# Input rows requested between the second and the third adaLN chunk of a block, on eight cores of one Trainium2 chip

## The chip, the cores and the metric

The kernel runs on all 8 cores of one Trainium2 chip, each with its own queues, TensorE (matmul), VectorE, ScalarE, GpSimd and a sync engine that here does nothing but request transfers. Every core computes 128 of the 1024 prompt rows and 8 of the 64 sample rows and needs nothing from the others while it runs. The time is that of the slowest core, in microseconds (us). The profile is that of core 2, the slowest in the execution that was recorded.

## The reference

One step of a one-layer encoder. Two groups of sequences, prompt (1024 rows) and sample (64 rows), share the weights, and each row has 2048 features:

```python
mod = silu(c) @ w_ada + b_ada
shift, scale, gate = split(mod, 3)
h = x * (1 + scale) + shift
qa, ka, va, ga, qb, kb, vb, gb, qi, ki, wi = split(h @ w_in)
oa = sliding_window_attention(qa, ka, va)       # 16 heads, window of 128
ob = top_k_attention(qb, kb, vb, qi, wi, ki)    # 16 heads, 256 keys picked by an indexer
y = concat(oa * silu(ga), ob * silu(gb)) @ w_out
out = layer_norm(alpha * x + gate * y)
```

Keys, values and indexer keys are outputs too. For the top-k attention every core needs the keys of all 1024 prompt rows, so each core projects all rows to keys and values, and only its own rows to queries and gates.

## The kernel before

**The first stage** computes `shift` and `scale` and projects the rows to keys, values and indexer queries. It is cut along the 2048 input features into eight blocks p = 0 to 7 (`NP`), each of two slices of 128 features (`PK`). A block needs

- four adaLN chunks ("ada", `ADA_PER`), 128 x 2048 floats each: the columns of `w_ada` for the 256 features of the block;
- the weights "first", 128 x 2192 floats: keys, values, indexer;
- its input rows `x_t`, 128 x 2192 floats: two slices of 1096 rows each.

Work of block p on the engines: TensorE multiplies the adaLN chunks (L984, `mod_step`) while it still does block p-1, a third of them after each of that block's units 0, 1 and 2, and turns the result after unit 3 (`mod_turn`). VectorE copies it (L693) and makes `shift` and `1 + scale` of it in L704 and L706 (`mod_columns`). ScalarE first copies the two slices of "first" rounded (L455, `hi_of`), then applies shift and scale to the rows in place, six instructions (L464, `modulate`). It does so in the order of its program: `hi_of` of a block stands ahead of `modulate` of that block. GpSimd makes the remainders of the weights (L618, `lo_of`, one a slice) and then copies the core's own rows (L629, `keep_rows`). VectorE splits the modulated rows into a rounded part (L716) and a remainder (L718), one slice after unit 7 and one after unit 10 of block p-1 (`split_h`). TensorE then multiplies block p: first the own sample rows (L1027), then 14 units of 6 matmuls each (L1011 to L1013), and VectorE adds each unit to what is kept (L731).

**Transfers.** The sync engine requests them one after the other, and waits where it has to, so a request stands behind all those in front of it. Weights go into a ring of six slots (`RING`): a chunk is requested when the chunk six places ahead has been used (`load_chunk`). For an adaLN chunk "used" means TensorE has multiplied it (`ada_used`), for "first" that the remainders are made and the own sample rows are multiplied (`lo_ready`, `first_used`). The rows have two buffers of their own: `load_x(p)` waits, from p = 2 on, until the rows of block p-2 are split (`h_split`) and the own ones kept (`h_kept`). The list `CHUNKS` gives the order of the weights: for each block four "ada" and then "first", and after block 7 the 48 tiles of the query, gate and output weights with 16 gate chunks. `load_x(0)` follows the fourth "ada" chunk of block 0; for the others, `load_x(i)` follows "first" of the same block. After the last one come the constants (L427 before, L425 in the changed kernel).

**The later stages.** When the last unit of block 7 is kept, ScalarE stores the keys and values (L482 is the first of these stores). TensorE then computes the indexer's logits between the first tiles; VectorE finds the top-k of the own rows, with MAX8 (L873) and MATCH_REPLACE8 (L875) in turn; and attention, output projection and layer norm follow.

Of the kernel before, what the change touches and what calls it, by code (L numbers as in the profile page):

```python
# [71 lines left out]
ADA_PER = KT // ADA_K  # L72
# [9 lines left out]
def ada_until(n):  # L82

    return sum(c[0] in ("ada", "gate") for c in CHUNKS[:n + 1])
# [70 lines left out]
def build(nc, ctx, io, outs):  # L155
# [22 lines left out]
    def cols(ap, n):  # L178
        return ap.rearrange("p (k n) -> p k n", n=n)
# [201 lines left out]
    @block.sync  # L381
    def _(sp):
        sp.dma_start(c_t, io["c_t"]).then_inc(c_loaded, 16)
        for dst, name in ((relb, "rel_bias"), (onehot, "onehot"), (onehot_s, "onehot_s")):
            sp.dma_start(dst, io[name]).then_inc(line_loaded, 16)

        def load_chunk(n):
            kind, i = CHUNKS[n]
            if n >= RING:

                before, m = CHUNKS[n - RING]
                if before in ("ada", "gate"):
                    sp.wait_ge(ada_used, ada_until(n - RING))
                elif before == "first":
                    sp.wait_ge(lo_ready, PK * (m + 1))
                    sp.wait_ge(first_used, m + 1)
                else:
                    sp.wait_ge(tile_done, m + 1)
            src = io[{"ada": "w_ada_first", "first": "w_first", "tile": "w_tiles", "gate": "w_ada_gate"}[kind]][i]
            sp.dma_start(ring[n % RING][:, 0:src.shape[1]], src).then_inc(ring_loaded[n % RING], 16)  # L400

        def load_x(p):
            if p >= 2:

                sp.wait_ge(h_split, PK * (p - 1))
                sp.wait_ge(h_kept, PK * (p - 1))
            sp.dma_start(xs[p % 2], cols(io["x_t"][p], XC)).then_inc(x_loaded[p % 2], 16)

        def load_sample_tabs(heads):

            sp.wait_ge(lines_stored, 16 * 4)
            for g, n, first, dst in ((1, SKEYS, 0, tab_sb), (0, SKEYS_A, A_FROM, tab_sa)):
                for h in heads:
                    sp.dma_start(dst[OWN_S * h:OWN_S * h + OWN_S, :],
                                 bass.AP(lines_s_d.tensor, (HEADS * g + h) * LINE_S + first, [[1, OWN_S], [1, n]])).then_inc(tabs_s_loaded, 16)

        for n, (kind, i) in enumerate(CHUNKS):
            load_chunk(n)
            if (kind, i) == ("ada", ADA_PER - 1):
                load_x(0)  # L420
            if kind == "first" and i:
                load_x(i)
            if kind == "first" and i == NP - 1:

                sp.wait_ge(lines_stored, 16 * 4)  # L425
                for dst, name in ((consts, "consts"), (ktb_s[:, 0:PAST], "cache_bk_t"), (kta_s[:, 0:WIN], "cache_ak_t"), (adm, "adm")):
                    sp.dma_start(dst, io[name]).then_inc(more_loaded, 16)  # L427
            if kind == "tile" and i < NT and i % 4 == 0:
                load_sample_tabs(range(i // 2, i // 2 + 2))
        for n in (0, 3, 2, 1):  # L430

            a, b = Y_PARTS[n]
            sp.wait_ge(y_ready[n], 1)
            sp.dma_start(outs["y_t"][:, ROWS * a:ROWS * b].rearrange("p (k n) -> p k n", n=ROWS), y[:, a:b, 0:ROWS]).then_inc(y_stored, 16)
        sp.wait_ge(y_stored, 16 * len(Y_PARTS))
        sp.wait_ge(kv_stored, 64)
# [175 lines left out]
    def _(pool):  # L612
# [36 lines left out]
        for i, (kind, _) in enumerate(ITEMS):  # L649
            if i and i - 1 + TAB_PAIRS < HP:  # L650
                mask_tab(i - 1 + TAB_PAIRS)
            n = {"a": 256, "s": SKEYS, "b": PROMPT}[kind]
            for w in range(2):
                if w == 0 or kind == "b":
                    pool.wait_ge(rden_ready, PART_AT[i] + w + 1)
                a, m = (w * 257, n) if kind == "a" else (w * SKEYS, (SKEYS, SKEYS_A)[w]) if kind == "s" else (0, n)
                v = slot(i, w if kind == "b" else 0)[:, a:a + m]
                ins = pool.tensor_scalar(v, v, stat[:, i, 4 + w:5 + w], 1.0, ALU.mult, ALU.mult)  # L658
                if w == 1 or kind == "b":
                    ins.then_inc(normed, 1)  # L660
            if i == HP // 2:
                pool.wait_ge(ends_loaded, 16 * 2)
                pool.tensor_scalar(alpha_x, alpha_x, ALPHA, 1.0, ALU.mult, ALU.mult).then_inc(x_scaled, 1)
# [732 lines left out]
```

## Time and profile before

| what | us |
|---|---|
| median of the two timed runs (506.53, 508.94) | 507.74 |
| the profiled execution | 504.68 |
| its span, first to last instruction, core 2 | 502.9 |
| spans of the eight cores | 499.2 to 502.9 |
| busy in the span: TensorE matmul | 439.1 (87%) |
| TensorE weight load | 367.7 (73%) |
| VectorE | 293.9 (58%) |
| ScalarE | 139.5 (28%) |
| GpSimd | 112.6 (22%) |
| 16 DMA engines, queue of the sync engine | 72.9% of their span, 122.15 MB |

The busy time of an engine is an average over stages that have different limits. TensorE's busy time is modelled, and at 87% it does not say that TensorE is the limit everywhere. The page also cuts the span into 40 slices of 12.6 us, each with its data rate. An idle engine is listed with what released it: "<-DMA kept<-in_w_first" behind an instruction says that it had waited until that transfer landed. "kept", "rows_plain", "weights_rounded" and the like are the memory regions of the program; `in_x_t` are the input rows, `in_w_first` and `in_w_ada_first` the weights of the first stage.

### The profile page before, as it was taken

The page shows a single profiled execution, that of the slowest core. Times are in us where ns is not written, and L with a number is a line of the kernel's source. Part 1 is how long each engine was busy: PE and PEld are TensorE (multiplying, and loading weights), DVE is VectorE, ACT ScalarE, POOL GpSimd, SP SyncE. Part 2 cuts the span into 40 slices and gives each one's busy share as a digit, 9 for nine tenths or more (in the row PEclk, how much of TensorE's full clock was granted, in tenths as well). Part 3 has the DMA queues.
Part 4 walks back from the last instruction along what each step waited for, and adds up shares of the span by engine and source line. Part 5 has one row for each costly group of instructions (what it writes and reads, how often), then busy time and mean ns, then how long its engine had stood idle before and what let it go on. Part 6 is the DMA issues. An engine that isn't in the chain of part 4 may idle for free.

```text
span 502.9 us, 10050 instructions; the slowest of 8 cores (499.2 to 502.9 us)
## 1 busy us (share of the span) xinstructions
PE 439.1 (87%) x4235; PEld 367.7 (73%) x4235; DVE 293.9 (58%) x566; ACT 139.5 (28%) x273; POOL 112.6 (22%) x105
## 2 busy tenths in 40 slices
PE   5429889799899896999999998999789999999960
PEld 1218788597687894599999997997455558999950
DVE  4054684664655851699999999965344442222245
ACT  1042242141240302522213311214563554101012
POOL 0053252251440513000011110210132131003634
PEclk9999999899799998999999999799899999999995
DMA  8999999999999984275999999497319999399202
GB/s 186 323 333 337 330 334 327 336 334 331 340 333 333 342 292 117 83 244 188 325 293 316 285 266 252 103 306 230 101 41 298 303 329 338 135 328 355 108 0 89
DMA packets 25180, 128.78 MB, mean 256 GB/s; under 512 B 2992, under 2 KB 10112, under 8 KB 10672
## 3 DMA queue, kind: packets, MB, share of 16 engines
q1 hardware_dynamic: 19616, 122.15, 72.9%
q10 hardware_dynamic: 5520, 6.00, 6.2%
q8 instruction: 33, 0.54, 0.4%
q14 instruction: 11, 0.09, 0.1%
HBM read 126.48 MB, written 1.66 MB: 255 GB/s over the span
## 4 chain that ended last, share of the span: by engine, by line
PE 48%; DVE 29%; DMA 13%; issue 3%; ACT 3%; POOL 1%; ACTq 1%; SPq 1%; POOLq 0%; DVEq 0%
DMA rows_plain<-in_x_t 13%; PE psum L1121 12%; DVE kept L873 9%; DVE rows_plain L875 9%; PE psum L1111 6%; PE psum L984 4%; PE psum L1189 4%; PE psum L1011 3%; PE psum L1215 3%; PE psum L1129 3%; PE psum L1162 3%; DVE rows_rounded L718 3%; PE psum L1012 2%; PE psum L1013 2%; DVE rows_rounded L716 2%
## 5 line engine op out<-in xcount | busy, mean ns | idle before, releaser
L1111 PEld LDWEIGHTS psum<-kept 128*128 128x128 f32 x1024 | 123.3, 193 | 7.9 <-issue 7.1
L1111 PE MATMUL psum<-kept 128*128 128x136 f32 x1024 | 127.2, 284 | 0.0
L1011 PE MATMUL psum<-weights_rounded,rows_rounded 128*128 128x320 f32 (+3 forms) x224 | 73.1, 326 | 17.3 <-DVE rows_rounded L718 6.9
L658 POOL TENSOR_SCALAR weights_plain<-weights_plain,kept 128x256 f32<-128x256 f32 (+3 forms) x34 | 26.6, 790 | 189.7 <-DVE kept L843 129.4
L1012 PE MATMUL psum<-weights_rounded,rows_rounded 128*128 128x320 f32 (+3 forms) x224 | 68.9, 307 | 0.0
L1013 PE MATMUL psum<-weights_rounded,rows_rounded 128*128 128x320 f32 (+3 forms) x224 | 68.7, 307 | 0.0
L731 DVE TENSOR_TENSOR kept<-kept,psum 128x320 f32<-128x320 f32 (+3 forms) x98 | 42.4, 457 | 41.5 <-PE psum L1013 41.2
L1011 PEld LDWEIGHTS psum<-weights_rounded,rows_rounded 128*128 128x128 f32 (+1 forms) x224 | 41.9, 187 | 26.4 <-issue 11.1
L618 POOL TENSOR_TENSOR weights_rounded<-kept,weights_rounded 128x1096 fp32r<-128x1096 f32 x16 | 41.9, 2642 | 85.3 <-ACT weights_rounded L455 85.3
L1121 PE MATMUL psum<-scoring_plain,kept 128*128 128x136 f32 x512 | 60.5, 279 | 0.0
L1121 PEld LDWEIGHTS psum<-scoring_plain,kept 128*128 128x128 f32 x512 | 59.7, 190 | 0.3 <-issue 0.3
L873 DVE MAX8 kept<-rows_plain 128x8 f32<-128x1024 f32 (+1 forms) x50 | 52.9, 1058 | 1.4
L875 DVE MATCH_REPLACE8 rows_plain<-kept,rows_plain 128x1024 f32<-128x1024 f32 (+1 forms) x50 | 52.0, 1041 | 0.0
L984 PE MATMUL psum<-kept 128*2 128x128 f32 x1024 | 39.0, 307 | 4.6 <-DMA kept<-in_w_ada_first 4.6
L1013 PEld LDWEIGHTS psum<-weights_rounded,rows_rounded 128*128 128x128 f32 (+1 forms) x224 | 42.0, 188 | 0.2
L1012 PEld LDWEIGHTS psum<-weights_rounded,rows_rounded 128*128 128x128 f32 (+1 forms) x224 | 42.0, 187 | 0.2
L455 ACT ACTIVATE weights_rounded<-kept 128x1096 fp32r<-128x1096 f32 x16 | 17.0, 1111 | 87.0 <-DMA kept<-in_w_first 87.0
L464 ACT ACTIVATE rows_plain<-rows_plain,kept 128x896 f32<-128x896 f32 (+2 forms) x48 | 28.9, 680 | 33.7 <-DMA rows_plain<-in_x_t 26.6
L984 PEld LDWEIGHTS psum<-kept 128*2 128x2 f32 x1024 | 26.4, 93 | 14.8 <-DMA kept<-in_w_ada_first 6.3
L558 ACT ACTIVATE weights_plain<-psum 128x512 f32<-128x512 f32 x42 | 23.6, 596 | 48.6 <-PE psum L1189 41.5
L547 ACT ACTIVATE weights_plain<-weights_plain,kept 128x257 f32<-128x257 f32 (+3 forms) x34 | 27.5, 812 | 33.8 <-DVE kept L817 33.3
L914 DVE SCALAR_TENSOR_TENSOR rows_plain<-psum,kept,scoring_plain 128x8 f32<-128x8 f32 (+1 forms) x32 | 7.7, 283 | 36.3 <-PE psum L1121 36.3
(171 smaller groups left out, 441.1 us busy)
## 6 DMA issues: line engine op xcount, KB each, us to landing
kept<-in_w_tiles SPq DMA_DIRECT2D x48, 1024.0 KB, 9.8
kept<-in_w_ada_first SPq DMA_DIRECT2D x32, 1024.0 KB, 15.8
kept<-in_w_ada_gate SPq DMA_DIRECT2D x16, 1024.0 KB, 9.2
rows_plain<-in_x_t SPq DMA_DIRECT2D x8, 1096.0 KB, 22.7
kept<-in_w_first SPq DMA_DIRECT2D x8, 1096.0 KB, 20.4
weights_plain<-bias_lines ACTq DMA_DIRECT2D x16, 256.0 KB, 5.8
scoring_plain<-in_x_rows ACTq DMA_DIRECT2D x1, 1088.0 KB, 11.0
out_y_t<-rows_plain SPq DMA_DIRECT2D x4, 272.0 KB, 2.9
```

The lines of the kernel that those rows point to most:

```text
L464: ins = act.activation(x[:, i, a:b], x[:, i, a:b], ACT.Identity, bias=m[:, i, w:w + 1], scale=m[:, PK + i, w:w + 1])
L547: ins = act.activation(v, v, ACT.Exp, scale=-1.0, bias=stat[:, i, w:w + 1], accum_out=stat[:, i, 2 + w:3 + w])
L618: pool.tensor_tensor(w_lo[v % SS], raw, w_hi[v % SS].bitcast(F32), ALU.subtract).then_inc(lo_ready, 1)
L731: dve.tensor_tensor(dst, dst, src, ALU.add).then_inc(kv_read, 1)
L873: dve.max(top, sc).then_inc(step, 1)
L875: dve.match_replace(sc, top, sc, TAKEN).then_inc(step, 1)
L984: ins = pe.matmul(bank(6 + p % 2)[32 * j:32 * j + 2, 0:P], c_t[:, 2 * k:2 * k + 2], w[:, P * j:P * j + P], start=(k == 0), stop=(k == KT - ...
L1011: pe.matmul(Z, hi, w_hi[f][:, c:c + n], start=(i == 0), stop=False)
L1012: pe.matmul(Z, hi, w_lo[f][:, c:c + n], start=False, stop=False)
L1013: ins = pe.matmul(Z, lo, w_hi[f][:, c:c + n], start=False, stop=(i == PK - 1))
L1111: ins = pe.matmul(bank(t % 2)[:, 0:ROWS], w[:, P * k:P * k + P], h_rows[:, k, :], start=(k == 0), stop=(k == KT - 1))
L1121: ins = pe.matmul(out_psum(t)[:, 0:ROWS], w[:, P * k:P * k + P], mixed[:, k, :], start=(k == 0), stop=(k == KT - 1))
```

## The change

The rows of a block are requested between its second and third adaLN chunk, for all eight blocks alike:

```diff
         for n, (kind, i) in enumerate(CHUNKS):
             load_chunk(n)
-            if (kind, i) == ("ada", ADA_PER - 1):
-                load_x(0)
-            if kind == "first" and i:
-                load_x(i)
+            if kind == "ada" and i % ADA_PER == ADA_PER // 2 - 1:
+                load_x(i // ADA_PER)
             if kind == "first" and i == NP - 1:
```

`load_x` itself, with its waits, stays as it is, and so do `CHUNKS` and the programs of all other engines. Only the sync engine's queue has another order. At the start of its program, from the first adaLN chunk through block 1, it held before:

```order
L400 DMA kept<-in_w_ada_first 128x2048 x4
L407 DMA rows_plain<-in_x_t 128x2192
L400 DMA kept<-in_w_first 128x2192
L400 DMA kept<-in_w_ada_first 128x2048
L400 DMA kept<-in_w_ada_first 128x2048 [waits ada_used] x3
L400 DMA kept<-in_w_first 128x2192 [waits ada_used]
L407 DMA rows_plain<-in_x_t 128x2192
```

and in the changed kernel, over the same two blocks:

```order
L400 DMA kept<-in_w_ada_first 128x2048 x2
L407 DMA rows_plain<-in_x_t 128x2192
L400 DMA kept<-in_w_ada_first 128x2048 x2
L400 DMA kept<-in_w_first 128x2192
L400 DMA kept<-in_w_ada_first 128x2048
L400 DMA kept<-in_w_ada_first 128x2048 [waits ada_used]
L407 DMA rows_plain<-in_x_t 128x2192
L400 DMA kept<-in_w_ada_first 128x2048 [waits ada_used] x2
L400 DMA kept<-in_w_first 128x2192 [waits ada_used]
```

The rows of block 0 have moved ahead of two adaLN chunks, those of block 1 ahead of two adaLN chunks and of "first". At the end of the stage, the same queue for block 7 and what follows it, before:

```order
L400 DMA kept<-in_w_ada_first 128x2048 [waits first_used,lo_ready]
L400 DMA kept<-in_w_ada_first 128x2048 [waits ada_used] x3
L400 DMA kept<-in_w_first 128x2192 [waits ada_used]
L407 DMA rows_plain<-in_x_t 128x2192 [waits h_kept,h_split]
L427 DMA kept<-in_consts 128x1985 [waits lines_stored]
```

and in the changed kernel:

```order
L400 DMA kept<-in_w_ada_first 128x2048 [waits first_used,lo_ready]
L400 DMA kept<-in_w_ada_first 128x2048 [waits ada_used]
L407 DMA rows_plain<-in_x_t 128x2192 [waits h_kept,h_split]
L400 DMA kept<-in_w_ada_first 128x2048 [waits ada_used] x2
L400 DMA kept<-in_w_first 128x2192 [waits ada_used]
L425 DMA kept<-in_consts 128x1985 [waits lines_stored]
```

The last transfer of the stage was the input rows of block 7 and is now the weights "first" of block 7. The wait on `h_kept` and `h_split` has moved with the rows.

## Rows read from the trace of the kernel before

**Rows 1.** The page, span in 40 slices: data rate of each, core 2.

```profile
GB/s 186 323 333 337 330 334 327 336 334 331 340 333 333 342 292 117 83 244 188 325 293 316 285 266 252 103 306 230 101 41 298 303 329 338 135 328 355 108 0 89
```

**Rows 2.** Table of stretches: from:to, length, busy time of each engine, clock, DMA.

```profile
core 2: us, PE busy (x) PEld busy (x) DVE busy (x) ACT busy (x) POOL busy (x), PEclk, DMA share, GB/s
155.00:174.00 19.00, 17.56 (x232) 15.50 (x233) 13.14 (x24) 5.74 (x8) 6.63 (x4) 0.99 0.99 335
...
187.00:212.00 25.00, 20.35 (x106) 12.52 (x106) 10.46 (x18) 9.21 (x15) 4.23 (x4) 0.93 0.39 112
212.00:312.00 100.00, 99.80 (x863) 94.02 (x861) 96.52 (x148) 24.18 (x73) 7.96 (x12) 1.00 0.87 268
```

**Rows 3.** Order of time, ScalarE, core 2: start, length, instruction, idle before, releaser.

```profile
83.68 2.13 ACT L455 ACTIVATE weights_rounded<-kept 128x1096 fp32r<-128x1096 f32 x2 [12.36 <-DMA kept<-in_w_first]
86.85 3.61 ACT L464 ACTIVATE rows_plain<-rows_plain,kept 128x896 f32<-128x896 f32 x6 [1.04 <-DMA rows_plain<-in_x_t]
...
123.21 2.13 ACT L455 ACTIVATE weights_rounded<-kept 128x1096 fp32r<-128x1096 f32 x2 [12.62 <-DMA kept<-in_w_first]
...
143.33 2.13 ACT L455 ACTIVATE weights_rounded<-kept 128x1096 fp32r<-128x1096 f32 x2 [12.52 <-DMA kept<-in_w_first]
...
162.20 2.13 ACT L455 ACTIVATE weights_rounded<-kept 128x1096 fp32r<-128x1096 f32 x2 [11.34 <-DMA kept<-in_w_first]
166.07 3.61 ACT L464 ACTIVATE rows_plain<-rows_plain,kept 128x896 f32<-128x896 f32 x6 [1.75 <-DVE kept L706]
```

**Rows 4.** DMA issues by line: size of one, median us to landing.

```profile
rows_plain<-in_x_t SPq DMA_DIRECT2D x8, 1096.0 KB, 22.7
```

**Rows 5.** Chain of waits, core 2: request of X(3) and X(5), us to landing.

```profile
64.20 22.62 DMA rows_plain<-in_x_t
...
104.42 22.75 DMA rows_plain<-in_x_t
```

**Rows 6.** Order of time, GpSimd, core 2: both remainders, of blocks 3 and 7.

```profile
84.88 5.15 POOL L618 TENSOR_TENSOR weights_rounded<-kept,weights_rounded 128x1096 fp32r<-128x1096 f32 x2 [12.82 <-ACT weights_rounded L455]
...
163.40 5.08 POOL L618 TENSOR_TENSOR weights_rounded<-kept,weights_rounded 128x1096 fp32r<-128x1096 f32 x2 [11.38 <-ACT weights_rounded L455]
```

**Rows 7.** Order of time, VectorE, core 2: a cast, L706, the last subtraction.

```profile
88.74 2.12 DVE L716 CAST rows_rounded<-rows_plain 128x1096 fp32r<-128x1096 f32 x1 [1.36 <-ACT rows_plain L464]
...
163.78 2.19 DVE L706 TENSOR_SCALAR kept<-kept 128x4 f32<-128x4 f32 x1
...
172.12 1.30 DVE L718 TENSOR_TENSOR rows_rounded<-rows_plain,rows_rounded 128x1096 fp32r<-128x1096 f32 x1
```

**Rows 8.** Order of time, TensorE, core 2: last adaLN products, start of block 7.

```profile
160.80 1.27 PE L984 MATMUL psum<-kept 128*2 128x128 f32 x40
...
173.48 0.42 PE L1011 MATMUL psum<-weights_rounded,rows_rounded 128*128 128x320 f32 x1 [1.11 <-DVE rows_rounded L718]
```

**Rows 9.** Order of time, sync engine's requests for block 7, core 2.

```profile
134.44 9.20 SPq L400 DMA_DIRECT2D kept<-in_w_ada_first  x4
...
144.62 0.63 SPq L407 DMA_DIRECT2D rows_plain<-in_x_t  x1
```

**Rows 10.** Order of time, ScalarE and VectorE, core 6 and then core 2.

```profile
184.19 0.36 ACTq L482 DMA_DIRECT2D out_kvb<-kept  x1
...
213.87 1.23 DVE L873 MAX8 kept<-rows_plain 128x8 f32<-128x1024 f32 x1
...
187.27 0.36 ACTq L482 DMA_DIRECT2D out_kvb<-kept  x1
...
216.66 1.23 DVE L873 MAX8 kept<-rows_plain 128x8 f32<-128x1024 f32 x1
```

**Rows 11.** Order of time, core 0: ScalarE takes up F(7); VectorE's L706 and L718.

```profile
161.33 2.13 ACT L455 ACTIVATE weights_rounded<-kept 128x1096 fp32r<-128x1096 f32 x2 [12.64 <-DMA kept<-in_w_first]
...
165.50 2.11 DVE L706 TENSOR_SCALAR kept<-kept 128x4 f32<-128x4 f32 x1
...
173.39 1.30 DVE L718 TENSOR_TENSOR rows_rounded<-rows_plain,rows_rounded 128x1096 fp32r<-128x1096 f32 x1
```

## Prediction, made before the changed kernel was run

> **What bounds the kernel now.** I read the page first, for the data rate over the span, then the table of stretches to see what limits which stage, then the order of time on ScalarE, GpSimd, VectorE and TensorE at the seams between the blocks. The change touches the first stage alone, in which eight blocks p = 0 to 7 are projected to keys and values. I write A for an adaLN chunk (four a block), F(p) for the key and value weights of block p, X(p) for its input rows.
>
> From the second slice to the fourteenth, up to about 175 us, the core takes in 323 to 342 GB/s; in the late part of that stretch the DMA share is 0.99, while TensorE, VectorE, ScalarE and GpSimd all have idle time [rows 1, 2]. So this stage runs at the pace at which bytes come in. ScalarE shows the beat: it takes up F(3) at 83.68 us and F(7) at 162.20 us, each time released by the landing [rows 3]. Four periods in 78.52 us are 19.6 us each.
>
> What does one X take of this stream? By size, 1096 KB = 1,122,304 bytes [rows 4] at the 335 GB/s of the table [rows 2] is 3.35 us. By the landings, X(3) is requested at 64.20 us and lands 22.62 us later, at 86.82; X(5) at 104.42 + 22.75 = 127.17 [rows 5]. F, requested just ahead of each, is taken up at 83.68 and 123.21 [rows 3], so X lands 3.14 and 3.96 us behind F. All this shows two things: transfers land in the order of their requests (had F and X shared the engines evenly, they would have landed together), and an X behind an F costs 3.1 to 4.0 us of stream, 3.4 as the value taken.
>
> What happens between the landing of F(p) and the first matmul of block p? ScalarE rounds the weights (2.13 us), GpSimd makes their two remainders, ScalarE modulates the rows, VectorE splits them. In block 7, F lands at 162.20; GpSimd works from 163.40 to 168.48 [rows 6]; VectorE's small addition L706 is issued at 163.78 and over at 165.97, modulation runs from 166.07 [rows 3], the last subtraction L718 ends at 173.42 [rows 7], and TensorE, which waited for it, starts block 7 at 173.48 [rows 8]. That is F + 11.3 us. In block 3 it is X that modulation waits for, until 86.85 [rows 3]; the cast behind it lasts 2.12 us and is over at 90.86, F + 7.2, where GpSimd's remainders end at F + 6.35 [rows 6, 7]. **X landing up to 4 us behind F costs nothing now: rounding, L706 and the remainders cover it.** F is what the tail starts from.
>
> **The change part by part.** It adds and removes no instruction, no byte and no wait; 8 requests move on the sync engine's queue. X(0) goes from behind the fourth A to behind the second, X(1) to X(7) from behind F to behind the second A, ahead of two A and F.
>
> *The request.* For p of 2 and up it waits until block p-2 is split and its rows are kept. The second A of block p, in front of it, waits until TensorE has used the first A of block p-1, and in program order TensorE does so after the first unit of block p-2, which itself has waited for the same split and the same kept rows. So the moved wait is always over when the queue comes to it: cost 0, nothing queues up behind it. X(7), requested at 144.62 us now, will go out in the middle of the group of four A that begins at 134.44 [rows 9].
>
> *The landings.* The first two A of each block keep their place in the stream. X(p) of the blocks from 1 on lands three transfers earlier, some 10 us. The third A, the fourth A and F(p) land one X later: **+3.4 us, between 3.1 and 4.0**. It does not add up over the blocks, since each transfer gives way to one X at most: F(7) takes the place that X(7) had. (F(0) keeps its place, since X(0) was ahead of it before.)
>
> *The tail behind F(7).* With X long there, modulation could start at the end of rounding, F + 2.13, instead of F + 3.87. But it waits for L706 besides, and that hangs on the fourth A, which stands directly before F then as now, and on TensorE's units of block 6, which move with F(6). So L706 is issued at F(7) + 1.6 and ends at F + 3.8, as now: gain 0. In blocks like block 3 modulation starts 1.0 us earlier, and its first half (half of 3.61 us) is over at F + 3.95; by then the second remainder has run since F + 3.8 (two of some 2.6 us from F + 1.2), and the cast, which now ends 0.8 us after that remainder, ends there again: gain 0 to 0.1. I take the tail as unchanged, 11.3 us.
>
> *What covers the rest.* Is the later fourth A a new wait for TensorE? Its last products with block 7's A start at 160.80 us [rows 8]; the fourth A lands one F before F(7), at 162.20 - 3.35 = 158.85, so 1.95 us early. A, F and TensorE's block move by the same 3.4 us, so it stays early. Does the stream run dry when TensorE asks 3.4 us later? The group that begins at 134.44 us finds everything up to X(6) still outstanding, which lands at 143.33 + 3.4 = 146.7 [rows 3, 9], 12.3 us of work. That shrinks to 8.9 us; none is lost. Were it to shrink below zero, each microsecond would cost one in every block. Block 0's own delay, at most 3.4 us, is covered because block 1 waits for F(1) anyway.
>
> *Behind the stage.* From 187 to 212 us the DMA share is 0.39, and from 212 to 312 us VectorE is busy for 96.5 of 100 us with the top-k [rows 2]. Nothing there comes at a fixed time that could absorb a delay. The cores bear it out: ScalarE's L482 marks the end of the stage, 184.19 us on core 6 and 187.27 on core 2; the first MAX8 of the top-k starts at 213.87 and 216.66 us, 29.7 and 29.4 later [rows 10]. A stage ending 3.08 us later passes on 2.79 us, so between 0.9 and all; I take all.
>
> *The sum.* +3.4 (F(7)'s place) + 0 (request) + 0 (tail) + 0 (A) = +3.4 us. The profiled execution took 504.68 us, of which the span is 502.9, and becomes 508.1. The median of the two timed runs, 507.74 (506.53 and 508.94), is 3.1 us above it; on that scale, on which I predict, it is 511.1 us. That is 0.7% more, less than the 2% that a measurement of this kernel can tell from no change.
>
> **A page against the rows.** L706 handles four columns, lasts 2.19 us in block 7 and ends where the first of GpSimd's two remainders does [rows 6, 7]. By the Trainium skill, page "SBUF — State Buffer", section "Who interferes with whom", VectorE and GpSimd share one pair of ports under an exclusive lock held for a whole instruction. The trace agrees, with this 2.19 us and the 2.12 us of the cast; by that rule a cast at F + 3.95 finds the lock taken and the sum stays +3.4, and without it the sum would be that of rival 2.
>
> **The rivals.**
>
> *1. L706 misses its gap (0.13).* On core 0, L706 of block 7 is issued at 165.50 us, F + 4.2, when the first remainder is over, ends at 167.61 with the second, and the last subtraction ends at 174.69, F + 13.4 [rows 11]. If the slowest core is hit so, which it is not now, the sum is 3.4 + 2.1 = +5.5 us: 513.2. It decides at L706 issued later than F + 3.8; it stands at F + 1.6 on core 2, and both move together, which speaks against it.
>
> *2. The cast gets in before the second remainder (0.09).* It needs modulation at F + 2.13 and 0.15 us of luck. Everything behind it, subtraction and the second pair included, would come up to 2.1 us earlier: +3.4 - 2.1 = +1.3 us, 509.0. L706 at F + 3.8 in block 7 speaks against it. Even so F's delay outweighs what X gains.
>
> *3. Not slower (0.11): F(7) does not land later.* The chain of waits runs through X(3) and X(5) [rows 5], as if X were what the blocks wait for. If outstanding transfers shared the engines instead of landing in order, F would land as it does and X earlier: 507.7 us, with rival 2's gain on top 505.6. It decides at F(7) taken up before 163.5 us. Against it stand the 3.14 and 3.96 us above. The Trainium skill, page "DMA: Bandwidth & Descriptors", section "Queues, rings and completion order", says that completions of one issuing engine are not first in, first out; these landings show no mixing of that size.
>
> *4. Slower by over 2% (0.02): the stream runs dry at each seam.* It needs TensorE's requests over 12 us late, and I find 3.4. With the queue empty for 1.4 us in each of seven periods it would be 9.8 us more than the sum's 3.4, or 521 us.
>
> **How the numbers follow.** The forecast has 0.65, the rivals 0.13, 0.09, 0.11 and 0.02. The forecast's own spread is 3.1 to 4.0 us from the landings, and some 2 us to either side from the executions, which lie between 504.68 and 508.94 us. Range 506.5 to 514.0 us: the low end takes in most of rival 3, the high end rival 1. Faster by over 2% (below 497.6 us) 0.01, slower by over 2% (above 517.9) 0.02, between them 0.97.
>
> **What would show it.** ScalarE's L464 is never released by X from block 1 on. F(7) is taken up near 165.6 us, 3.4 later, with the period still 19.6 us. TensorE's block 7 starts near 176.9 us, still F + 11.3; L482 comes near 190.7 and MAX8 near 220.1. I am wrong if F(7) stands still, if the tail is nearer 9 us, if the period changes, or if the 3.4 us at L482 are gone by the end.

## The result, and the profile after

| what | before | after |
|---|---|---|
| median, us | 506.33 (33 runs) | 508.38 (34 runs) |
| mean core span, us | 501.7 | 504.0 |
| profiled execution, us | 504.68 | 510.41 |
| its span; the eight cores | 502.9; 499.2 to 502.9 | 508.6; 502.1 to 508.6 |

The ratio of the times is 1.0039, with a 95% interval of 1.0023 to 1.0055: the changed kernel is 2.0 us slower (1.2 to 2.8), a small loss but one that is clear of noise. "Mean core" is the mean span of all eight cores: of the changed kernel over these runs, of the kernel before over 30 runs that stood beside e9 to e12 below, since core spans of the 33 runs above are not on record. It differs by 2.35 us, with a standard error of 0.2. On some chips one die, or both, stood at a lower granted clock in many runs (0.88 to 0.92 against about 0.95) and took some 20 us longer, so the times of the experiments leave such cores out, while the landmarks of the first stage, where these cores do not stand out, keep them.

In the changed kernel the lines below the edit stand two lower: L453 rounds the weights, L462 modulates, L704 is the small addition, L714 the cast, L716 the subtraction, L480 the first store of keys.

ScalarE in order of time, core 6, the slowest one (start, length, instruction, idle before and releaser), answers to [rows 3]:

```profile
48.41 2.13 ACT L453 ACTIVATE weights_rounded<-kept 128x1096 fp32r<-128x1096 f32 x2 [15.61 <-DMA kept<-in_w_first]
...
90.38 3.62 ACT L462 ACTIVATE rows_plain<-rows_plain,kept 128x896 f32<-128x896 f32 x6 [1.79 <-DVE kept L704]
...
146.07 2.13 ACT L453 ACTIVATE weights_rounded<-kept 128x1096 fp32r<-128x1096 f32 x2 [14.85 <-DMA kept<-in_w_first]
...
165.92 2.13 ACT L453 ACTIVATE weights_rounded<-kept 128x1096 fp32r<-128x1096 f32 x2 [14.21 <-DMA kept<-in_w_first]
167.95 3.60 ACT L462 ACTIVATE rows_plain<-rows_plain,kept 128x896 f32<-128x896 f32 x6
...
192.06 0.37 ACTq L480 DMA_DIRECT2D out_kvb<-kept  x1
```

F is still what each block waits for, and X never is: in block 3 modulation waits for L704, where it waited for X before; in block 7 it waits for nothing. So X did come early, and won nothing.

The sync engine's requests for block 7, core 6, answer to [rows 9]:

```profile
137.23 3.26 SPq L400 DMA_DIRECT2D kept<-in_w_ada_first  x2
140.59 0.47 SPq L407 DMA_DIRECT2D rows_plain<-in_x_t  x1
142.22 2.40 SPq L400 DMA_DIRECT2D kept<-in_w_ada_first  x2
145.16 0.33 SPq L400 DMA_DIRECT2D kept<-in_w_first  x1
```

X(7) goes out as soon as the second A is out; its own wait holds nothing up.

GpSimd and VectorE behind F(7), core 6, in order of time, answer to [rows 6, 7]:

```profile
167.12 5.07 POOL L616 TENSOR_TENSOR weights_rounded<-kept,weights_rounded 128x1096 fp32r<-128x1096 f32 x2 [12.61 <-ACT weights_rounded L453]
```

```profile
166.27 0.17 DVE L704 TENSOR_SCALAR kept<-kept 128x4 f32<-128x4 f32 x1
169.83 2.94 DVE L714 CAST rows_rounded<-rows_plain 128x1096 fp32r<-128x1096 f32 x1
...
175.08 0.72 DVE L714 CAST rows_rounded<-rows_plain 128x1096 fp32r<-128x1096 f32 x1
175.84 1.30 DVE L716 TENSOR_TENSOR rows_rounded<-rows_plain,rows_rounded 128x1096 fp32r<-128x1096 f32 x1
```

Modulation began early enough that the first cast is issued at 169.83, F + 3.9. It takes 2.94 us and ends 0.6 us behind GpSimd's remainders (167.12 + 5.07 = 172.19); the second one, with GpSimd quiet, takes 0.72 us. The remainders cover whatever X gained, and the last subtraction ends at 177.14, F + 11.2. (By the Trainium skill, page "SBUF — State Buffer", section "Who interferes with whom", VectorE and GpSimd share a pair of ports, and whichever holds it keeps the other out for its whole instruction; these two lengths agree.)

TensorE at the start of block 7, core 6, answers to [rows 8]:

```profile
174.55 0.39 PE L1009 MATMUL psum<-weights_rounded,rows_rounded 128*128 128x260 f32 x1 [1.54 <-DVE kept L729]
175.46 0.63 PE L1025 MATMUL psum<-kept 128*8 128x130 f32 x16
177.19 0.63 PE L1009 MATMUL psum<-weights_rounded,rows_rounded 128*128 128x320 f32 x1 [1.10 <-DVE rows_rounded L716]
177.62 0.47 PE L1010 MATMUL psum<-weights_rounded,rows_rounded 128*128 128x320 f32 x1
```

The page's issue row has X at 15.1 us from request to landing, where [rows 4] had 22.7: the core no longer waits behind F for it.

```profile
rows_plain<-in_x_t SPq DMA_DIRECT2D x8, 1096.0 KB, 15.1
```

One pair of profiles is not enough for 2 us. The table has four landmarks of the first stage, as means over the eight cores of each profile: ScalarE takes up F(1) and F(7), the last subtraction before block 7 ends, ScalarE stores the first keys.

| profile | F(1) | F(7) | split | store | F(7) to split | split to store |
|---|---|---|---|---|---|---|
| before | 43.85 | 161.29 | 173.08 | 185.79 | 11.78 | 12.71 |
| before, again (e5) | 43.84 | 162.53 | 174.06 | 186.73 | 11.52 | 12.67 |
| after | 47.29 | 165.43 | 176.65 | 189.80 | 11.22 | 13.14 |
| after, again (e1) | 46.82 | 163.19 | 174.61 | 187.12 | 11.42 | 12.51 |
| after, again (e9) | 47.26 | 165.24 | 176.61 | 189.46 | 11.37 | 12.85 |

F(1) moves by 3.3 us (47.12 against 43.85) and hardly scatters. F(7) moves by 2.7, the split by 2.4, the store by 2.5, and these scatter by 1 to 2.7 us from one profile of a kernel to the next. Over all profiles that have either order (four with the order of before, seven with X ahead of F; e6 to e8, e10, e14 and e15 below are among them) F(1) moves by 3.5, F(7) by 3.0, the split and the store by 2.9 us, the last three with a standard error of 0.4 to 0.5. From the store to the first MAX8 it is 29.5 and 29.7 us before and 29.4 to 29.8 after, and from the store to the end of the span 315.0 us in both (standard error 0.4 and 0.3), so the later stages pass the delay on.

### The profile page after: what moved, and what is told of

It is laid out like the page before. It is cut to its first block, busy times and chain, and to the rows that moved or that the text cites. A ratio compares the mean times of both kernels' runs of the same rounds, so it can differ in the third digit from the quotient of the medians.

```text
span 508.6 us, 10050 instructions; the slowest of 8 cores (502.1 to 508.6 us)
## 1 busy us (share of the span) xinstructions
PE 439.5 (86%) x4235; PEld 368.4 (72%) x4235; DVE 297.5 (58%) x566; ACT 138.9 (27%) x273; POOL 115.1 (23%) x105
## 4 chain that ended last, share of the span: by engine, by line
PE 54%; DVE 31%; issue 4%; DMA 4%; ACT 2%; POOL 2%; ACTq 1%; SPq 1%; POOLq 0%; DVEq 0%
PE psum L1119 12%; DVE kept L871 9%; DVE rows_plain L873 9%; PE psum L1109 6%; PE psum L982 6%; PE psum L1009 5%; DVE rows_rounded L714 4%; PE psum L1011 4%; PE psum L1010 4%; DMA kept<-in_w_ada_first 4%; PE psum L1187 3%; DVE rows_rounded L716 3%; PE psum L1213 3%; PE psum L1127 3%; PE psum L1160 3%
## 5 line engine op out<-in xcount | busy, mean ns | idle before, releaser
L1009 PE MATMUL psum<-weights_rounded,rows_rounded 128*128 128x320 f32 (+3 forms) x224 | 73.6, 329 | 19.6 <-DVE rows_rounded L716 6.9
L982 PE MATMUL psum<-kept 128*2 128x128 f32 x1024 | 37.5, 297 | 8.8 <-DMA kept<-in_w_ada_first 7.5
L453 ACT ACTIVATE weights_rounded<-kept 128x1096 fp32r<-128x1096 f32 x16 | 17.0, 1111 | 95.5 <-DMA kept<-in_w_first 95.5
L462 ACT ACTIVATE rows_plain<-rows_plain,kept 128x896 f32<-128x896 f32 (+2 forms) x48 | 28.8, 679 | 27.6 <-DVE kept L704 27.6
## 6 DMA issues: line engine op xcount, KB each, us to landing
rows_plain<-in_x_t SPq DMA_DIRECT2D x8, 1096.0 KB, 15.1
```

What stands on the lines that cost most here:

```text
L462: ins = act.activation(x[:, i, a:b], x[:, i, a:b], ACT.Identity, bias=m[:, i, w:w + 1], scale=m[:, PK + i, w:w + 1])
L982: ins = pe.matmul(bank(6 + p % 2)[32 * j:32 * j + 2, 0:P], c_t[:, 2 * k:2 * k + 2], w[:, P * j:P * j + P], start=(k == 0), stop=(k == KT - ...
L1009: pe.matmul(Z, hi, w_hi[f][:, c:c + n], start=(i == 0), stop=False)
```

## The experiments

The times below are mean spans of undisturbed pairs of cores, against those of the kernel before on the same chip, with their standard error. Stage landmarks are means over eight cores of one profile, read as in the table above.

**The two kernels again (e1, e5, e9).** Nothing edited.

> The changed kernel as it is, once more, for a second profile of all eight cores and for the yardstick of the other runs. In its first profile ScalarE takes up F(7) (weights of block 7) at 165.4 us on the mean of eight cores, 4.1 us later than in the profile of before, and the stage ends 4.0 us later, but the timed ratio is only 1.0039 (2.0 us). Theory 1 (place in the stream, all of it passed on): F(7) near 165 us again and a ratio nearer 1.007, the 1.0039 being chance. Theory 2 (place in the stream, but the kernel before loses something at this seam that the changed one does not): F(7) near 165 us and a ratio of 1.003 to 1.005 again. Rival (the profile of before was a quick one): stage end near 189 us, and the profile of before is the odd one.

> The kernel before as it is, for a second profile of its first stage. In its first profile the last subtraction of block 7 comes F(7) + 11.2 us on six cores and F(7) + 13.3 on two (L706 issued 3.9 and 4.2 us behind F(7), between GpSimd's two remainders). Theory 2 (this seam costs the kernel before something that it does not cost the changed one): again one to three cores at F(7) + 13.3. Rival: that was chance, none or all as in the changed kernel (none of 16 cores in two profiles). Ratio 1.000.

> The changed kernel a third time, beside the others of this group, to see whether its 2.0 us are smaller than the 3.2 us that the variant with the rows directly ahead of F showed on undisturbed cores. Theory (F's place is all, and the two are one and the same): undisturbed cores 2.5 to 3.3 us over before, F(1) near 47.2 us as in both, F(7) 164 to 165. Rival (rows three transfers early are better than one early): 2.0 us again.

After: +2.0 ± 0.6 us (e1) and +2.7 ± 0.25 (e9, ratio 1.0040, 1.0012 to 1.0068). Before: +0.2 ± 0.4 (e5). The result repeats, and 3.4 us lies over two standard errors above each of the three mean-core figures of the changed kernel (2.35, 2.0 and 2.7); by its ratio, e9 alone would just allow it.

**Only X(7) early (e2, e11, e18).** The other seven stay where they were.

```diff
-            if kind == "first" and i:
+            if kind == "first" and 0 < i < NP - 1:
                 load_x(i)
+            if (kind, i) == ("ada", (NP - 1) * ADA_PER + 1):
+                load_x(NP - 1)
```

> Only the input rows of block 7 are requested early, between its second and third adaLN chunk; the others stay behind F as before. Theory (the place of F(7) in the stream decides, each earlier block is hidden): F(7) is taken up some 3.4 us later than before, F(1) to F(6) as before (F(1) near 43.9 us), the ratio is that of the whole change, 1.003 to 1.005. Rival (the cost is gathered at every seam): a seventh of it, ratio 1.000 to 1.001.

> Only the rows of block 7 early, once more, for the seam. In its first profile F(7) comes 22.4 us behind F(6) instead of 19.4, TensorE waits longer before block 7, and the 14 units of block 7 take 13.5 us on the mean core instead of 12.7: on six of eight cores TensorE begins them at its lower clock. Theory (a late F(7) behind an F(6) that is not late lets TensorE's clock fall at the seam): the units take over 13.2 us on the mean again, and the kernel is 3.5 us or more over before, more than the whole change. Rival (chance): 12.7 us and 2 to 3 us over before.

+3.5 ± 0.5 us (e2), +4.0 ± 0.4 (e11, ratio 1.0081, 1.0049 to 1.0113), +2.9 ± 0.6 (e18). One X moved costs more than eight moved. That nothing adds up over the blocks is shown. But the cost isn't F(7)'s alone: F(7) comes at 163.73, 165.01 and 164.08, the tail is 11.2 us on every core, and split to store takes 13.51, 14.16 and 13.33 us instead of 12.7.

**X(0) to X(6) early, X(7) left behind F(7) (e3).**

```diff
-            if (kind, i) == ("ada", ADA_PER - 1):
-                load_x(0)
-            if kind == "first" and i:
+            if kind == "ada" and i % ADA_PER == ADA_PER // 2 - 1 and i // ADA_PER < NP - 1:
+                load_x(i // ADA_PER)
+            if (kind, i) == ("first", NP - 1):
                 load_x(i)
```

> The input rows of blocks 0 to 6 are requested early, those of block 7 stay behind F(7), the last transfer of the stage as before. Theory (place of F(7)): F(1) to F(6) are taken up some 3.4 us later, F(7) where it was before (161 to 162 us), ratio 0.999 to 1.001. Rival (cost at every seam): ratio 1.003, with F(7) late.

+1.2 ± 0.4 us. F(1) moves by 3.0 us. F(7), with the same bytes ahead of it as before, comes at 159.78 us, 2.1 earlier than on the mean of the two profiles of before, and the seam takes that back: F(7) to split is 13.3 to 14.7 us on all eight cores (mean 13.56), so the split ends at 173.34 and the store comes at 185.66, about as before. ScalarE, then VectorE, core 0:

```profile
158.62 2.12 ACT L455 ACTIVATE weights_rounded<-kept 128x1096 fp32r<-128x1096 f32 x2 [7.86 <-DMA kept<-in_w_first]
164.98 3.61 ACT L464 ACTIVATE rows_plain<-rows_plain,kept 128x896 f32<-128x896 f32 x6 [4.24 <-DVE kept L706]
```

```profile
163.49 0.16 DVE L704 TENSOR_TENSOR kept<-psum,kept 128x8 f32<-128x8 f32 x1
163.69 1.20 DVE L706 TENSOR_SCALAR kept<-kept 128x4 f32<-128x4 f32 x1
```

Modulation starts at F(7) + 6.4 and waits for L706. I took this for rival 1 (L706 kept out by GpSimd) and for the cause of what the changed kernel gives back, and tried to take L706 away.

**Without L706 (e7, e8, e14, e15, and e12 with e3's order).** The 1 is added once to the scale columns of the bias, at VectorE's start (the wait for the bias moves with it; the wait lines are not shown):

```diff
-            dve.tensor_tensor(mod[p % 2], src, b, ALU.add).then_inc(mod_added, 1)
-            dve.wait_ge(mod_added, p + 1)
-            dve.tensor_scalar(mod[p % 2][:, PK:, :], mod[p % 2][:, PK:, :], 1.0, None, ALU.add).then_inc(mod_ready, 1)
+            dve.tensor_tensor(mod[p % 2], src, b, ALU.add).then_inc(mod_ready, 1)
...
+        scale_bias = b_col.rearrange("p (q j) -> p q j", j=4)[:, :, 2:4]
+        dve.tensor_scalar(scale_bias, scale_bias, 1.0, None, ALU.add).then_inc(mod_added, 1)
```

> The kernel before without L706: the 1 of 1 + scale is added once to the bias columns at the start, so nothing small on VectorE has to wait for GpSimd's remainders at a seam. Theory 2: every core starts block 7 at F(7) + 11.2 us, the cores at F(7) + 13.3 are gone, and the kernel gains some 0.5 us on the mean core, ratio 0.998 to 1.000. Rival (L706 has no part in it): the cores at F(7) + 13.3 stay, ratio 1.000.

> The changed kernel without L706 in the same way. At the seam before block 7 it never missed the gap, so removing L706 gives it nothing. Theory 2 (the cost of the later F(7) is partly given back only because the kernel before misses its gap on some cores): ratio to before 1.004 to 1.006, and against the kernel before without L706 it is 3 us or more slower, the whole of F(7)'s delay. Rival (the give-back has another cause): it is 2 us slower than the kernel before without L706.

> Rows of blocks 0 to 6 early, those of block 7 behind F(7), and L706 taken away (its 1 is added to the bias columns once at the start). With L706, all eight cores had it 3.9 us or more behind F(7) and started block 7 at F(7) + 13.3 to 14.7. Theory (L706 caught behind GpSimd's second remainder costs 2.1 us at the seam): without it F(7) + 11.3 to 12.2 on all cores, and the stage ends 1.5 us or so earlier for the same F(7), the time at or just below before's (-1 to 0 us on undisturbed cores). Rival (F(7) close behind F(6) costs whatever L706 does): F(7) + 13.3 stays, 1.2 us over before as with L706.

> The kernel before without L706 on a chip that is hopefully undisturbed, for the time of the slowest core. Theory (the slowest core of the kernel before is often one that missed the gap): gap between the slowest and the mean core below the 3.4 us measured for before, ratio 0.997 to 0.999. Rival: ratio 1.000.

> The changed kernel without L706 beside it. Theory (only the misses of the kernel before make the slowest core's 2.0 us smaller than the mean core's 2.7): ratio 1.003 to 1.005 to before, and 2.7 us or more over the kernel before without L706. Rival: 2.0 us over it.

Order of before: +0.2 ± 0.4 and +0.15 ± 0.6 us. Changed order: +3.3 ± 0.4 and +2.5 ± 0.5. So without L706 the change costs 3.1 and 2.35 us: more than with it in one pair, the same in the other. L706 itself is worth nothing that can be told, and one core each of e14 and e15 still has a tail over 13 us (13.5 and 13.1). And e12, e3's order without L706, costs +1.4 ± 0.3 (ratio 1.0034, 1.0010 to 1.0057) with a tail of 13.72 us: modulation starts earlier than in e3, at F(7) + 4.0 to 6.2, but the split does not end earlier. So my reading of e3 was half of it. What else holds the tail shows on core 2 of e12, ScalarE, TensorE and VectorE in order of time:

```profile
161.07 2.12 ACT L455 ACTIVATE weights_rounded<-kept 128x1096 fp32r<-128x1096 f32 x2 [7.75 <-DMA kept<-in_w_first]
167.16 3.61 ACT L464 ACTIVATE rows_plain<-rows_plain,kept 128x896 f32<-128x896 f32 x6 [3.96 <-DVE kept L702]
```

```profile
158.22 0.41 PE L1011 MATMUL psum<-weights_rounded,rows_rounded 128*128 128x320 f32 x1 [0.59 <-DVE rows_rounded L714]
...
164.09 1.27 PE L984 MATMUL psum<-kept 128*2 128x128 f32 x40
...
166.30 0.27 PE L992 MATMUL psum<-kept 128*128 128x128 f32 x1
```

```profile
166.90 0.16 DVE L702 TENSOR_TENSOR kept<-psum,kept 128x8 f32<-128x8 f32 x1
...
170.16 0.49 DVE L727 TENSOR_TENSOR kept<-kept,psum 128x320 f32<-128x320 f32 x1 [0.40 <-PE psum L1013]
170.56 0.72 DVE L712 CAST rows_rounded<-rows_plain 128x1096 fp32r<-128x1096 f32 x1
...
174.35 1.30 DVE L714 TENSOR_TENSOR rows_rounded<-rows_plain,rows_rounded 128x1096 fp32r<-128x1096 f32 x1
```

TensorE starts block 6 at 158.22; its last adaLN products for block 7 and the turn stand behind units 2 and 3 of that block; L702 follows at 166.90 and modulation at 167.16, 8.9 us behind the start of block 6. Its first half is over 1.8 us later, yet the cast L712 starts only at 170.56: in VectorE's program it stands behind the addition of unit 7 of block 6 (L727 at 170.16), 12.3 us behind the start of that block. The last subtraction ends at 175.65, 17.4 us behind the start of block 6. F(7) is not in this chain at all.

On all eight cores of e12 the cast comes 1.5 us behind the first half of modulation, on five the splits of blocks 6 and 7 end 17.4 or 17.5 us apart, and no two splits before blocks 2 to 7 are closer in any of the profiles. With block 6 starting at F + 11.3, block 7 can't start before F(6) + 28.7. As long as F(7) comes 19.6 us behind F(6) that is F(7) + 9.1, and hidden behind the 11.3. In e3 and e12 neither X(6) nor X(7) lies between F(6) and F(7), the distance is about 16 us (19.6 less one X), and it is about F(7) + 12.7, and later where block 6 itself starts late. In e3 both hold the tail: on six of eight cores the cast follows at once (0.03 to 0.06 us) on the modulation that L706 had kept waiting, and on the other two on unit 7; without L706 unit 7 stands close behind.

The timed loss of both kernels, 1.2 and 1.4 us, is not seen in their stages, whose stores come at 185.66 and 186.92 against 185.79 and 186.73 in the two profiles of before; that stays open.

An F that comes early lengthens the tail on single cores of the two plain kernels too. In their five profiles there are 240 seams before blocks 2 to 7; in 8 of them the tail is 13.3 us or more, and these are the 8 where L706 is issued at F + 3.9 or later, each with an F at most 18.9 us behind the last (the steady period is 19.6). In all 8 the cast follows modulation at once, so here L706 does hold the tail. So rival 1's point of decision was right, and what pushes a core over it is an F that comes early behind the one before. In seven more seams, all of the changed kernel, the tail is 12.0 to 12.2 us and the cast stands behind unit 7.

**The constants ahead of F(7) (e4).** The constants (992.5 KB, a little less than an X), not X(7), push F(7) back; X(7) stays behind F(7). The request is taken out of its old place behind X(7), which the cut does not show.

```diff
         for n, (kind, i) in enumerate(CHUNKS):
+            if (kind, i) == ("first", NP - 1):
+                sp.dma_start(consts, io["consts"]).then_inc(more_loaded, 16)
             load_chunk(n)
```

> The kernel before with one change: the constants (992 KB, 3.0 us of the stream at 335 GB/s) are requested ahead of F(7) instead of behind X(7). No byte more. A dose of delay for F(7) that has nothing to do with the input rows. Theory 1 (a later F(7) is passed on whole): F(7) and the end of the stage 3.0 us later, ratio 1.006. Theory 2 (part of the delay of F(7) is given back at the seam, whatever causes it): ratio 1.003 to 1.004. Rival (the changed kernel's cost comes from the moved rows themselves, not from F's place): ratio 1.000.

+3.1 ± 0.5 us, about that of X(7) alone, with no X earlier. F(7) comes at 163.56, the tail is 11.2 us although modulation waits for X(7) until F + 3.2 to 4.0, and split to store takes 13.97 us. The cost of moving X(7) is the cost of anything of its size ahead of F(7), and X(7) behind F(7) costs the tail nothing.

**X right ahead of F (e6, e10).** `load_x(p)` after the fourth A.

> The input rows of every block are requested directly ahead of F, behind the fourth adaLN chunk: F loses the same 3.4 us of the stream, but the rows are early by one transfer and not by three. Theory (F's place and the seam behind it are all): F(7), the tail and the time as in the changed kernel, ratio 1.003 to 1.005. Rival (how early the rows are, or the third and fourth adaLN chunk behind them, matters): another time than the changed kernel's, by over 1 us.

> The variant with the rows directly ahead of F once more. Theory (same as the changed kernel): within 0.7 us of it on undisturbed cores. Rival: 1.2 us slower again.

+3.2 ± 0.4 and +2.35 ± 0.25 us (e10: ratio 1.0039, 1.0017 to 1.0060), like the changed kernel. How early X comes makes no difference that these runs can tell; that it stands ahead of F does.

**Keeping TensorE busy before block 7 (e13, e16, e17, with e18 as control).** Why does block 7 itself take longer when only X(7) is moved? In e11 TensorE waits for 2.8 to 4.2 us in the 8 us before it (mean 3.5), twice as long as in the kernel before (0.6 to 2.4, mean 1.4). These kernels add unused small matmuls there: e13 to e2's kernel, 20 ahead of the last unit of block 6 and 8 ahead of block 7, e16 to e7's kernel, 8 and 8. The cut is that of e13:

```diff
+            if p == NP - 1:
+                warm(8)
...
+                if (p, u) == (NP - 2, NU - 1):
+                    warm(20)
```

> Only the rows of block 7 early (as in the two runs that were slower than the whole change), and TensorE kept busy through its waits at the seam before block 7 with 20 + 8 small matmuls whose results are not used. Theory (a wait of 3.3 to 4.2 us at this seam drops TensorE's clock, and block 7's 14 units take 13.5 to 14.2 us instead of 12.3): the units take 12.3 us on nearly all cores, F(7) stays at 164 to 165 us, and the kernel is some 1.5 us quicker than without the small matmuls, ratio 1.004 to 1.006 instead of 1.008. Rival (the clock has another cause): units of 13.5 us or more again, ratio 1.008.

> The kernel before without L706 and with 8 + 8 small matmuls in TensorE's waits at the seam before block 7: a candidate for quicker than both. Theory: every core starts block 7 at F(7) + 11.2 and runs its units in 12.3 us, stage end 0.8 us earlier on the mean core and more on the slowest, ratio 0.996 to 0.999. Rival (the small matmuls themselves delay block 7, or other seams decide): ratio 1.000 or above.

+5.3 ± 0.5 us (e13) and +1.1 ± 0.5 (e16): mis-sized. In e13 the group of 20 took 4.8 us, and TensorE came to block 7 2.1 to 4.7 us late; in e16 it was 0.9 to 3.1 us. Neither time tells anything about the clock, but the traces do: on all 16 cores the products of block 7 with 320 columns run at full speed (0.31 us, the first some 0.40). With 9 and 3:

> As e13 (only X(7) moved, small unused matmuls in TensorE's two waits before block 7), but with 9 and 3 of them instead of 20 and 8, since in e13 each took 0.23 us and they overran the waits by some 3 us. Now they take 2.1 and 0.7 us, inside the waits of 3 us that only X(7) leaves. If the granted clock after the wait is what makes block 7 long: first matmuls of block 7 at 0.31 us instead of 0.47, the stretch from the last subtraction to the first store of keys 12.3 to 12.8 us instead of 13.5 to 14.2, the mean core 1.0 to 1.8 us under that of e18. If the length comes from something else (memory traffic behind F(7), the products themselves): 13.5 us or more as before, the time of e18.

> The kernel of e2 and e11 again, as the control of e17 on the same chip: 3.0 to 4.0 us over the kernel before on the mean core, 13.5 to 14.2 us from the last subtraction to the first store of keys, with the first matmuls of block 7 at 0.47 us on most cores.

+1.7 ± 0.5 us with the matmuls and +2.9 ± 0.6 without: by the times alone this difference, 1.1 ± 0.8, is not clear of noise. The stage shows more. From split to store it is 12.40 us on the mean of e17's cores against 13.33 in e18 and 14.16 in e11. TensorE's table of stretches over block 7 (length, busy, granted clock, DMA share), one core of e11 and the same of e17:

```profile
core 2: us, PE busy (x), PEclk, DMA share, GB/s
176.00:190.00 14.00, 13.05 (x73) 0.76 0.74 253
```

```profile
core 2: us, PE busy (x), PEclk, DMA share, GB/s
176.00:190.00 14.00, 10.78 (x81) 1.00 0.72 244
```

All eight cores of e17 have 1.00; of e11 seven lie between 0.76 and 0.90 and one at 1.00. TensorE at the seam, core 0 of e11 and then core 2 of e17 (L1036 are the added matmuls, L1013 the units):

```profile
173.22 0.58 PE L1013 MATMUL psum<-weights_rounded,rows_rounded 128*128 128x260 f32 x1 [2.76 <-DVE kept L733]
...
176.29 0.47 PE L1014 MATMUL psum<-weights_rounded,rows_rounded 128*128 128x320 f32 x1
```

```profile
168.21 2.25 PE L1036 MATMUL psum<-kept 128*128 128x136 f32 x18
170.80 0.39 PE L1013 MATMUL psum<-weights_rounded,rows_rounded 128*128 128x260 f32 x1 [0.34 <-DVE kept L733]
...
173.69 0.31 PE L1014 MATMUL psum<-weights_rounded,rows_rounded 128*128 128x320 f32 x1
```

After the wait the same matmul takes 0.47 us instead of 0.31, the lower of the two levels (1.2 GHz), for part of block 7; with the wait filled it never does. So in e2, e11 and e18 the granted clock costs 0.9 to 1.8 us (13.33 to 14.16, less 12.40). The kernel before pays a part of that too (12.69 on its two profiles), so it makes 0.6 to 1.5 us of what they lose against it.

In the changed kernel with all X moved, F(6) to F(7) is 19.5 us on the mean of three profiles (22.7 with X(7) alone, 19.2 before). In the first of them the waits are 1.1 to 2.8 us, and three of eight cores get the lower clock. The table of stretches, cores 4, 5 and 6:

```profile
core 4: us, PE busy (x), PEclk, DMA share, GB/s
176.00:190.00 14.00, 13.19 (x96) 1.00 0.73 253
core 5: us, PE busy (x), PEclk, DMA share, GB/s
176.00:190.00 14.00, 12.99 (x75) 0.77 0.72 250
core 6: us, PE busy (x), PEclk, DMA share, GB/s
176.00:190.00 14.00, 12.90 (x77) 0.76 0.75 244
```

Cores 5 and 6 are the two slowest of that execution, with spans of 507.9 and 508.6 us, where the other six end at 504.8 or earlier. In the kernel before two of eight cores had it in each profile, mostly for a shorter time (0.96 and 0.98 over the same stretch; 0.99 and 0.88 in e5). Over all profiles block 7 has it on 4 of 16 cores before, on 7 of 24 after and on 21 of 24 with X(7) alone.

No version beats both kernels: e7 and e14 equal the kernel before. The filling matmuls in the kernel before, with 9 and 3 of them, were not run; the lower clock costs its block 7 about 0.4 us on the mean core (12.69 less 12.3) and some 1.5 us on 4 of 16 cores, so there is little to gain on the mean, and what the slowest core would gain is open.

## Why the prediction was right and where it was wrong

- **The order of landings: right.** F(1) moves by 3.3 us, within 3.1 to 4.0. Rival 3 (shared engines, F stands still) is out. The Trainium skill, page "DMA: Bandwidth & Descriptors", section "Queues, rings and completion order", says that completions are not first in, first out; in none of these profiles did an A, F or X, all of 1.0 to 1.1 MB, land out of order. In e4, too, X(7) landed 3.2 to 4.0 us behind F(7).
- **F(7) later by one X, not by seven: right in kind.** e2 shows that one X alone costs no less than all.
- **F(7)'s size, +3.4 us: too large, and this is the step that failed.** It moved by 2.7 us in the profiles of the two kernels, by 3.0 ± 0.4 over all profiles of either order. With profiles of one kernel 1.2 to 2.2 us apart at F(7) this may be the 3.3 of F(1) or less; the times give 2.35 us on the mean core.
- **The request, the fourth A, the stream running dry: right, nothing each.** From F(1) to F(7) the period is 19.4 to 19.7 us on the mean, in the two profiles of before 19.6 and 19.8. Rival 4 is out.
- **The tail "F + 11.3, gain 0": right for the core that was read, wrong as a constant.** X early gains nothing, since the remainders hold the cast until the same moment; rival 2 was not seen before block 7. But the tail depends on the distance to the F before. With F early it grows to 13.4 us, as rival 1 had it, and a second chain, through unit 7 of the block before, which the prediction did not have, gives the same or more. In the kernel before 3 of 16 cores stood there before block 7, after 0 of 24 (longest 12.0); the mean went from 11.65 to 11.34, so 0.3 us came back here.
- **Block 7's own length was not a term of the sum, and should have been.** It is 12.3 us at full clock and up to 15 where the clock falls. Over the five profiles it came out nearly even (12.69 before, 12.84 after), but it weighs on which core is slowest, and it is 13.67 us with X(7) alone, which makes that dearer than all eight.
- **Passed on whole: right** (29.4 to 29.8 us from store to MAX8, 315.0 from store to the end of the span in both kernels).
- **The sum: +3.4 forecast, +2.0 measured** (1.2 to 2.8), below even the low end of 3.1. The mis-sized term is F(7)'s place with the seam behind it: 2.7 us at F(7) and 2.4 at the split (3.0 and 2.9 over all profiles), where 3.4 stood for both. The rest, from 2.35 on the mean core to 2.0 on the slowest, is within the errors of both; it may be those 3 slow cores of before. The kernels without L706 don't settle it, so this stays open. So does why F(7) in e3 and e12 comes 1.6 us earlier than before on their mean, with the same bytes ahead of it.
- **The absolute time: 511.1 against 508.38.** Half of that miss is the two timed runs: their median was 507.74, that of 33 runs 506.33.
- **"2% is what a measurement can tell": wrong.** The interval is 0.16% to either side, and it shows a loss where I forecast a time that can't be told from no change. A sum of 0.7% with no part of the other sign was reason enough to forecast a small loss outright.

## What to carry to other kernels

In a stage that runs at the pace of its transfers, what counts is the place in the stream of the transfer that the longest chain of work hangs on: anything moved ahead of it delays it by its own size, once, and anything that lands while that chain still works is free where it is. Price a seam between blocks not as a constant behind the last landing, but as the latest of the chains that end there, one from this landing and one from the start of the block before, and look at every instruction that an engine's program puts ahead of the step. And after any change that makes TensorE's waits longer, read its granted clock in the stretch behind the wait, on every core.

## What the runs showed of the hardware that I had not expected

- Waits of TensorE of about 3 us in all, behind a busy stretch, are followed on 21 of 24 cores by matmuls of 0.47 instead of 0.31 us over part of the next 14 units, which then take 12.8 to 15.1 us instead of 12.3. The length of the waits alone does not tell it: on 4 of 16 cores of the kernel before the clock fell though the longest single wait was 1.1 us (1.4 to 2.1 us in all), and with 2.6 us in all it stayed on core 3 of the changed kernel. Small matmuls of no use in that wait bring the 12.3 us back (12.40 on the mean of e17's cores).
- Those small matmuls (128x136, f32, two passes each) took about 0.24 us apiece: 2.25 us for 9 and 4.8 us for 20, more than I had allowed for.
- An addition over four columns was held up by GpSimd's remainders exactly as a cast over 1096 columns was, yet taking it out of the kernel gave nothing (0.2 and 0.15 us, both within their error).
